# Second mixture of experts: eight experts in five runs of up to 128 slots, with units of 1792 columns

## The edit

Two experts of 64 slots are put into one run, side by side in TensorE's columns, each tile with its own expert's weights; the third large expert gets 96 slots (three tiles of 32) and shares a run with the one of 32. The five runs stand in three teams. A unit is 1792 hidden columns (two units for each expert), in four PSUM banks of 448. A piece is 1.8 MB, in runs of 7 KB (w1, w3) and 14 KB (w2) for each partition; there are nine places, eight in `ring` and one in the buffer of the layer norm's gains. Two middle buffers of 1792 columns serve a run, out of three. The three gate pieces of the closing layer go into freed places. The conditional second pass takes the third expert twice.

```diff
+RUN_F = 1792
+RUN_PIECE = 2 * RUN_F
+RUN_BLOCK = RUN_F // 4
+RUN_PLACES = 9
-        WIDTHS = ((CAP2, SMALL, SMALL), (CAP2, SMALL, SMALL), (CAP2, SMALL // 2))
-        RANKS = ((0, 3, 4), (1, 5, 6), (2, 7))
-        PARTS = [(f0, min(2 * 512, F2 - f0)) for f0 in range(0, F2, 2 * 512)]
+        RUNS = ((0,), (1, 2), (3,), (4, 5), (6, 7))
+        TEAMS = ((0, 1), (2, 3), (4,))
+        RANKS = (0, 3, 4, 1, 5, 6, 2, 7)
+        CAPS = (CAP2, SMALL, SMALL, CAP2, SMALL, SMALL, 96, 32)
+        NU = F2 // RUN_F
+            for team in TEAMS:
+                for u in range(NU):
+                    for what in ("w1", "w3", "w2"):
+                        for r in team:
+                            order += [(m, what, u, a) for a in range(4) for m in RUNS[r]]
+        SENT_FIRST = [v for v in EATEN if v[0] == 0][:RUN_PLACES]
+        SENT = SENT_FIRST + [v for v in EATEN if v not in SENT_FIRST]
+            for v in SENT_FIRST:
+                sp.wait_ge(*run_free(v))
+                run_piece(v, slice(0, 1))
             sp.wait_ge(*bl["dve"]("over"))
+            def rows_piece(r, what, u, a):
...
+                for m in RUNS[r]:
+                    pe.wait_ge(*piece_landed((m, what, u, a)))
...
+                for i in range(2):
+                    k = 2 * a + i
+                    for b in range(4):
+                        if k == 0:
+                            bank_free(r, what, u, b)
+                        for m, at, width in tiles_of(r):
+                            kw = {} if width == P else {"tile_position": (0, at)}
+                            ins = mm(ps[at:at + width, b, 0:RUN_BLOCK], run_x(r)[:, k, at:at + width],
+                                     w[m][:, i, b * RUN_BLOCK:(b + 1) * RUN_BLOCK], start=(k == 0), stop=(k == KD - 1), **kw)
...
+            def bank_free(r, what, u, b):
...
+                if what == "w3" and r == team[0]:
+                    pe.wait_ge(run_silu, fourth(team[-1], u, b))
+                elif what == "w3":
+                    pe.wait_ge(run_hid, fourth(team[0], u, b))
+                elif r != team[0]:
+                    pe.wait_ge(run_silu, fourth(team[0], u, b))
+                elif i > 0:
+                    pe.wait_ge(run_hTs, 4 * (i - 1) + b + 1)
...
+            def team_pe(g):
...
+                for u in range(NU):
+                    for r in team:
...
+                        for a in range(4):
+                            rows_piece(r, "w1", u, a)
...
+                        if u == 0 and r == team[0] and g > 0:
+                            team_scatter(g - 1)
+                    for r in team:
+                        for a in range(4):
+                            rows_piece(r, "w3", u, a)
+                    for r in team:
...
+                        run_turned(r, u)
+                        for a in range(4):
...
+                            down_piece(r, u, a)
```

More of the change, by code:

```diff
@@ L332, in build @@
         yg = cut(work, 4352, D)
[L334 to L343, removed]
+        x_ga, x_sc, x_scT = cut(work, 0, TT, 2, P), cut(work, 512, TT, 2, P), cut(work, 1024, 2, TT, P)
+        x_mid = [cut(work, 1536 + 1792 * i, 1792) for i in range(3)]
+        x_y = [cut(work, 6912 + D * i, D) for i in range(2)]
         at_rt = [0]
@@ L362, in build @@
         over, over8 = rt(1), rt(8)
-        tables, at_rt = work, [8192]
+        tables, at_rt = work, [8960]
         key, rank_e, rank_of, rev8, cap_of, count_of = (rt(E2) for _ in range(6))
@@ L420, in build @@
             sem("e_" + n) for n in ("sel", "gathered", "xg", "scT", "turned", "silu", "hidden", "hT", "hTs", "yg", "scattered", "added"))
[L421 to L424, removed]
+        run_rows, run_silu, run_hid, run_hTd, run_hTs, run_sel_w, run_sel, run_gath, run_xg, run_scT, run_y, run_scat, run_add = (
+            sem("run_" + n) for n in ("rows", "silu", "hidden", "hT", "hTs", "sel_w", "sel", "gathered", "xg", "scT", "y",
+                                      "scattered", "added"))
+        last_y = sem("last_y")
+        run_landed = [sem(f"run_landed_{n}") for n in range(RUN_PLACES)]
         more_done1, more_done2, more_added1 = sem("more_done1"), sem("more_done2"), sem("more_added1")
@@ L527, in halves @@
[L527 to L533, removed]
-            order = []
[L536 to L550, removed]
-            return order
@@ L553, in build @@
[L553 to L596, removed]
+            return MOE0 + N_EATEN - E2 * len(MOE) + MOE.index((what, u)) + 1
@@ new lines, in tiles_of, with side_of, team_of, rows_in_order @@
+        def tiles_of(r):
+            out = []
+            for m, at, n in slots_of_run(r):
+                w = n if n in (P, SMALL) else 32
+                out += [(m, at + w * i, w) for i in range(n // w)]
+            return out
+        def side_of(r):
+            return TEAMS[team_of(r)].index(r)
+        def team_of(r):
+            return [r in team for team in TEAMS].index(True)
+        def rows_in_order():
+            return [(r, what, u) for team in TEAMS for u in range(NU) for what in ("w1", "w3") for r in team]
@@ new lines, in runs_in_order, with pieces_in_order @@
+        def runs_in_order():
+            return [(r, u) for team in TEAMS for u in range(NU) for r in team]
+        def pieces_in_order():
+            order = []
+            for team in TEAMS:
[3 more added lines that the diff above has]
+                            order += [(m, what, u, a) for a in range(4) for m in RUNS[r]]
+            return order
+        ROWS_AT = {v: i for i, v in enumerate(rows_in_order())}
@@ new lines, in build @@
+        RUN_AT = {v: i for i, v in enumerate(runs_in_order())}
+        EATEN = pieces_in_order()
+        EATEN_AT = {v: i for i, v in enumerate(EATEN)}
+        SENT_FIRST = [v for v in EATEN if v[0] == 0][:RUN_PLACES]
+        SENT = SENT_FIRST + [v for v in EATEN if v not in SENT_FIRST]
+        PLACE_OF, TURN_OF = {}, {}
+        for i, v in enumerate(SENT):
+            PLACE_OF[v] = (7, 0, 1, 2, 3, 4, 5, 6, 8)[i] if i < RUN_PLACES else PLACE_OF[EATEN[i - RUN_PLACES]]
+            TURN_OF[v] = sum(PLACE_OF[w] == PLACE_OF[v] for w in SENT[:i])
@@ new lines, in build, with run_place, run_free @@
+        N_EATEN = len(EATEN)
+        LAST_ROWS = [v for v in EATEN if PLACE_OF[v] == RUN_PLACES - 1][-1]
+        ple_first, ple_gates = PLACE_OF[EATEN[N_EATEN - RUN_PLACES]], [PLACE_OF[v] for v in EATEN[N_EATEN - RUN_PLACES + 1:][:3]]
+        def run_place(i):
+            return lnp.rearrange("p n d -> p (n d)")[:, 0:RUN_PIECE] if i == RUN_PLACES - 1 else cut(ring, RUN_PIECE * i, RUN_PIECE)
+        def run_free(v):
+            i = SENT.index(v)
+            if i >= RUN_PLACES:
+                return used, MOE0 + (i - RUN_PLACES) + 1
+            at = PLACE_OF[v]
+            if at == RUN_PLACES - 1:
+                return bl["dve"]("ln1 1 1")
+            return used, MIX1 + (2, 2, 3, 4, 6, 6, 6, 0)[at]
@@ new lines, in piece_landed, with eaten, block_done, fourth @@
+        def piece_landed(v):
+            return run_landed[PLACE_OF[v]], 16 * (TURN_OF[v] + 1)
+        def eaten(r, what, u):
+            return used, MOE0 + EATEN_AT[RUNS[r][-1], what, u, 3] + 1
+        def block_done(r, what, u, b):
+            if b == 3:
+                return eaten(r, what, u)
+            return run_rows, 3 * ROWS_AT[r, what, u] + b + 1
+        def fourth(r, u, b):
+            return 4 * RUN_AT[r, u] + b + 1
+        def mid_buffers(r, u):
+            n, s = NU * team_of(r) + u, side_of(r)
+            return x_mid[(n + s) % 3], x_mid[(n + 2 * (1 - s)) % 3]
@@ L598, in read_dense, with run_x, selected @@
+        def run_x(r):
+            team = TEAMS[team_of(r)]
+            s = side_of(r)
+            return cut(xT[:, :, :].rearrange("p k s -> p (k s)"), 0, KD, len(team) * P)[:, :, s * P:(s + 1) * P]
+        def selected(r):
+            return RUNS[r][-1] + 1
         def read_dense(what, u):
@@ L791, in _ @@
-            sp.wait_ge(*bl["dve"]("over"))
[L792 to L795, removed]
-                        continue
[L797 to L802, removed]
+                    src = src[:, 2 * a:2 * a + 2, u * RUN_F:(u + 1) * RUN_F]
@@ new lines, in run_piece @@
+                    dst = dst.rearrange("p (k f) -> p k f", f=RUN_F)
+                sp.dma_start(dst, src).then_inc(run_landed[PLACE_OF[v]], 16)
+            for v in SENT_FIRST:
+                sp.wait_ge(*run_free(v))
+                run_piece(v, slice(0, 1))
+            sp.wait_ge(*bl["dve"]("over"))
+            for team in TEAMS:
+                members = [m for r in team for m in RUNS[r]]
+                which = {0: slice(0, 1)} if 0 in members else {}
+                for v in SENT[RUN_PLACES:]:
+                    if v[0] not in members:
+                        continue
+                    sp.wait_ge(*run_free(v))
+                    if v[0] not in which:
+                        which[v[0]] = ranked(order_i[0:1, v[0]:v[0] + 1])
```

(203 more changed lines are left out.)

457 lines of the change are left out of this document (77 added, 380 removed).

## The program it belongs to

```python
def swiglu(h, w1, w3, w2):
    return (jax.nn.silu(h @ w1) * (h @ w3)) @ w2

def moe_swiglu(h, w_router, w1, w3, w2):
    B, S, D = h.shape                      # 1, 256, 1024
    t = h.reshape(B * S, D)
    logits = (t @ w_router).astype(jnp.float32)
    top_vals, top_idx = lax.top_k(logits, TOP_K)      # TOP_K = 2
    top_w = jax.nn.softmax(top_vals, axis=-1)
    gates = jnp.sum(jax.nn.one_hot(top_idx, N_EXPERTS_2, dtype=jnp.float32) * top_w[..., None],
                    axis=1).astype(h.dtype)
    out = jnp.zeros_like(t)
    for e in range(N_EXPERTS_2):
        out = out + gates[:, e:e + 1] * swiglu(t, w1[e], w3[e], w2[e])
    return out.reshape(B, S, D)
```

## Where the time went without the edit

| | before |
|---|---|
| three executions, median | 1852.3 us (1850.29 to 1853.62) |
| span of the profiled execution | 1847.9 us |
| TensorE matmul busy | 1727.2 us, 93% |
| VectorE, ScalarE busy | 444.1 us, 197.5 us |
| granted TensorE clock, mean | 0.976 |
| HBM read | 543.51 MB, 295 GB/s over the span |
| last piece of the experts issued | 1777.6 us after the span's start |
| last w2 matmuls of the experts begin | 1796.5 us |

### One profiled run, no edit

The page is one execution under the profiler, slowest core; times in us unless marked ns, Lnnn a source line. Parts: engine busy times, 40 slices in busy tenths (PEclk is TensorE's granted clock), DMA queues, the critical chain, the costliest instruction groups (busy, mean ns, idle before and its releaser), DMA issues.

```text
span 1847.9 us, 21680 instructions
## 1 busy us (share of the span) xinstructions
PE 1727.2 (93%) x9492; PEld 914.1 (49%) x9492; DVE 444.1 (24%) x772; ACT 197.5 (11%) x332; POOL 40.4 (2%) x126
## 2 busy tenths in 40 slices
PE   8989997777999999999999999999999999999988
PEld 6679564343854444548563333354333334444443
DVE  2776531112632000037340010110101001100003
ACT  2352111111121000010210000000000000000011
POOL 4002000000000000000000000000000000000000
PEclk9999999899999999999999999999999999999999
DMA  7031659999665332452388999999999999999991
GB/s 278 4 137 73 252 240 421 422 422 405 233 237 182 137 137 68 147 205 67 141 318 337 409 417 409 417 397 409 417 409 417 409 417 397 411 413 414 408 394 41
DMA packets 136508, 548.24 MB, mean 297 GB/s; under 512 B 7585, under 2 KB 12818, under 8 KB 109282
## 3 DMA queue, kind: packets, MB, share of 16 engines
q1 hardware_dynamic: 133280, 540.67, 74.0%
q0 software_dynamic: 1664, 5.05, 0.8%
q10 hardware_dynamic: 1474, 1.19, 0.2%
HBM read 543.51 MB, written 1.05 MB: 295 GB/s over the span
## 4 chain that ended last, share of the span: by engine, by line
PE 74%; DMA 14%; DVE 6%; SPq 2%; ACT 1%; issue 1%; ACTq 0%; DVEq 0%
PE ps L2127 15%; PE ps L2134 10%; DMA ring<-in_w_down 7%; PE ps L2168 7%; DMA ring<-in_exp_w 6%; PE ps L2176 5%; PE ps L2010 4%; PE ps L1984 4%; PE ps L2025 4%; PE ps L1882 3%; PE ps L1835 3%; PE ps L1774 2%; PE ps L1954 2%; PE ps L1922 2%; PE ps L1665 1%; PE ps L1546 1%
## 5 line engine op out<-in xcount | busy, mean ns | idle before, releaser
L2127 PE MATMUL ps<-ring,xT 128*128 128x512 f32 x592 | 258.4, 594 | 3.5 <-DMA ring<-in_exp_w 2.6
L2134 PE MATMUL ps<-ring,xT 128*64 128x512 f32 (+3 forms) x1312 | 193.2, 480 | 3.1 <-DMA ring<-in_exp_w 3.1
L2127 PEld LDWEIGHTS ps<-ring,xT 128*128 128x128 f32 x592 | 111.3, 190 | 144.8 <-issue 138.9
L3072 DVE TENSOR_TENSOR work<-work,ps 128x512 f32<-128x512 f32 (+3 forms) x32 | 38.3, 1197 | 475.8 <-PE ps L2127 341.1
L2168 PE MATMUL ps<-ring,work 128*128 128x512 f32 x320 | 144.4, 609 | 8.0 <-DMA ring<-in_exp_w 4.5
L2134 PEld LDWEIGHTS ps<-ring,xT 128*64 128x64 f32 (+1 forms) x1312 | 73.5, 127 | 114.9 <-issue 97.4
L2168 PEld LDWEIGHTS ps<-ring,work 128*128 128x128 f32 x320 | 61.5, 195 | 87.0 <-issue 83.9
L2176 PE MATMUL ps<-ring,work 128*64 128x512 f32 (+1 forms) x576 | 96.2, 523 | 1.9 <-DVE work L3082 1.9
L1265 ACT ACTIVATE work<-ps 128x512 f32<-128x512 f32 (+3 forms) x32 | 21.1, 660 | 718.0 <-PE ps L2127 401.5
L1835 PE MATMUL ps<-xT,ring 128*128 128x256 f32 x384 | 86.3, 389 | 0.0
L1752 PE MATMUL ps<-ring,work 128*32 128x256 f32 x944 | 61.2, 414 | 20.4 <-DMA ring<-in_w_up 19.3
(11 more groups left out here) (540 smaller groups left out, 1674.2 us busy)
## 6 DMA issues: line engine op xcount, KB each, us to landing
ring<-in_exp_w SPq DMA_DIRECT2D x147, 2048.0 KB, 23.6
work<-in_exp_w SPq DMA_DIRECT2D x21, 2048.0 KB, 23.6
ring<-in_w_down SPq DMA_DIRECT2D x32, 1024.0 KB, 18.8
ring<-in_w_up SPq DMA_DIRECT2D x31, 1024.0 KB, 19.1
ring<-in_dense_w SPq DMA_DIRECT2D x15, 2048.0 KB, 8.1
ring<-in_w_gate SPq DMA_DIRECT2D x28, 1024.0 KB, 17.5
ring<-in_w_in SPq DMA_DIRECT2D x6, 2048.0 KB, 13.8
ring<-in_w_in SPq DMA_DIRECT2D x8, 1104.0 KB, 15.4
```

The costliest lines, as they stand in the source:

```text
L2127: ins = mm(ps[:, bank + b, :], slots_k(m, k), w[:, i, b * 512:(b + 1) * 512], start=start, stop=stop)
L2134: ins = mm(ps[n * j:n * (j + 1), bank, 0:c], slots_k(m, k), columns, start=start, stop=stop, tile_position=(0, n * j))
```

## Expected

The prediction took DMA and TensorE as nearly coinciding limits, with TensorE holding the first two teams. 25 us less from DMA, with 8 to 10 us given back, left about 17 us: 1835 us, range 1813 to 1860 us.

## Timing with the edit

New time over old: 0.9929, so faster.

The changed kernel takes 1834.89 us (median of 5 executions, 1834.11 to 1837.98) beside 1852.30 us of the kernel before (5 executions). The medians lie 17.4 us apart, a quotient of 0.9906; the ratio on record is not this quotient but 0.9929, 95% interval [0.9907, 0.9950], a gain of 13 us with an interval of 9 to 17 us. The profiled execution took 1834.11 us, its span is 1832.3 us, 15.6 us shorter than that of the kernel before.

The account below looks back on a forecast made before the run.

Parts of the forecast that it names:

- two terms of its sum: Expert stage: 25 us less from faster DMA with longer runs, and 8 to 10 us given back for TensorE and the ring.
- The two limits nearly coincide: Stretch at 1130 us: DMA engines at 1.03 with 407 GB/s while TensorE is 100% busy at full clock.
- TensorE's saving of 37 us: Last group: 5 full-width experts' work instead of 5.25, about 37 us less, where TensorE waits for weights anyway.
- 420 to 423 GB/s by a fixed cost per run: Expert weight transfers: 7 and 14 KB runs estimated at 420 to 423 GB/s, about 835 us, 25 us less.
- gives back 8 to 10 us: First two teams: TensorE holds them at 325 to 335 us each; ring sometimes full, sometimes empty, costing 8 to 10 us.
- About 17 us in the expert stage, the tail as it is: Expert stage: about 17 us gained after the give-back; the tail behind it stays unchanged.
- More is on its way before the order of the experts is known: Early loads: all nine early pieces belong to the known expert, so more is sent before the order is known.
- The way to a slower kernel: Four PSUM banks: TensorE waits 4 us more in ten run-units, DMA gain lost, about 1875 us; slower by over 0.2%: 0.22.

## Looking back

### Why the prediction came out where it did

The main cause of the measured gain (17.4 us between the medians, 13 us by the ratio) is the length of the DMA runs, the contiguous pieces in which the weights go to each partition. The weights of the second experts are 352.3 MB, and the DMA engines are full from about 1030 us to the end of that stage in both kernels; with 7 and 14 KB runs in place of 2, 4 and 8 KB they move 419 instead of 411 GB/s. With the w1 and w3 runs cut to 3.5 KB and all else of the change kept, the rate was 412 GB/s and the time that of the kernel before (ratio 0.9998 [0.9983, 1.0014]); with as many transfers but 7 KB runs the gain stayed (0.9905).

The forecast of 1835 us beside 1834.89 us measured is in part luck: two terms of its sum were too large and cancel, and 4 us of the shorter span lie outside the stage to which it gave the whole gain. Point by point:

- *The two limits nearly coincide, and TensorE's saving of 37 us lies where it waits for weights anyway.* The outcome is right, the reason given is not: in the kernel before, TensorE was idle for 12.0 of the 216.7 us of the last group, 3.1 us of that for weights. The saving is worth nothing because the DMA engines are full there (share 1.02). With 37 us of TensorE work put back into the last team, that team took 211.5 us beside 211.1, and the kernel 1836.49 us at the ratio 0.9928 against 0.9929 of the change.
- *420 to 423 GB/s by a fixed cost per run, 25 us less.* The mechanism is right and the term is too large. The stretches run at 419 (7 KB) and 427 GB/s (14 KB), and the mean from 1030 to 1760 us is 421 where TensorE had less to do, against 411 before: 352.33 MB at these are 837 and 857 us, 20 us less and not 25. The prediction's base was a little low (410). Its rate was a little above its own rows: a fixed cost per run through 387 GB/s at 2 KB and 411 for the mix of 4 and 8 KB gives 419 for the mix of 7 and 14 KB.
- *TensorE needs 325 to 335 us for each of the first two teams, holds them, and gives back 8 to 10 us.* The step is right in kind and mis-sized: TensorE was busy for 311.0 and 308.1 us there, and at 421 GB/s the transfers of a team, three eighths of all, take 314 us. With 84 us of TensorE's work left out there (96 of the w2 products), the two teams took 622.5 instead of 627.9 us, and the kernel 1831.19 us, ratio 0.9911 [0.9891, 0.9931]: some 3 us less, not resolved from zero, while TensorE's waits rose from 2 to 59 us. By the rates it is 841 us at 419 GB/s instead of 837 at 421. So 4 to 5 us were given back, about half of what was forecast.
- *About 17 us in the expert stage, the tail as it is.* The forecast's own terms leave 15 to 17 us, and the two terms as measured leave 16. The stage became only 11.5 us shorter, the start came 1.5 us earlier and the tail became 2.6 us shorter, for a reason that was not traced. Up to 1030 us both kernels move the same (268 and 269 GB/s from 870 us), so the longer runs can only act on what is left. The last piece of the experts was issued at 1777.6 us before and landed 14.7 us later; after, it was issued at 1746.3 us and landed 29.8 us later. Counted from the first w1 product, it lands 14.7 us sooner, and 3.2 us of that are lost behind it: TensorE needs 9.3 us from there to the end of the stage, nearly all of it for w2 products at a granted clock of 0.67, and needed 6.1.
- *More is on its way before the order of the experts is known.* It was, and gained nothing: the first team became 5 us longer. From 870 to 1030 us the kernel before and the kernel after move the same:

```profile
870.00:1030.00 160.00, 153.40 (x688) 83.77 (x688) 51.76 (x125) 20.18 (x27) 0.00 (x0) 0.98 0.69 268
```

```profile
870.00:1030.00 160.00, 148.12 (x669) 85.43 (x669) 42.85 (x114) 22.30 (x32) 0.00 (x0) 0.96 0.69 269
```

  The last number is GB/s. After, 151 against 43 GB/s move from 910 to 930 us, but 250 against 392 from 950 to 970 us: five of the nine places hold pieces of the first expert's w3 and w2, which are read only after the pair's w1, so the pair's first pieces come late, and TensorE waits 6.5 us for weights between 935 and 1000 us; in the kernel before it waits for none in the first team. That the order of the pieces is the reason is read from the program; no run tries another order.
- *The way to a slower kernel, 4 us in each of ten run-units through the four PSUM banks.* It did not come. From 1000 to 1800 us TensorE waits 4.3 us for VectorE in the transposes and w2 products; its w1 and w3 products wait there for neither ScalarE nor VectorE.

### What to carry to other kernels

Where a stage is bound by DMA, read the rate in each stretch against the length of its runs before counting matmuls: here 7 KB moved 2.5% more than 4 KB, and 37 us of TensorE work were worth nothing. An engine that is 100% busy beside a full DMA share may still not be the limit: taking work away from it shows what it holds, and putting work in shows what a saving is worth. Read the granted clock beside such a trial: here it fell from 0.99 to 0.95 with work taken out and rose from 0.93 to 0.98 with work put in, so the busy time changed by less than the work. A larger early load need not gain: here most of what was sent first was not what was read first.

### What the runs showed of the hardware

Rate by length of run (the contiguous piece for one partition), each in a stretch of one kind of weight: 387 GB/s (2 KB), 405 (3.5 KB), 409 (4 KB), 419 to 420 (7 KB), 421 (8 KB), 427 (14 KB). Worked out from the points at 3.5 and 14 KB, a run costs its bytes at 435 GB/s and about 10 ns on its engine besides; this estimate gives 385, 409, 419 and 421 GB/s for 2, 4, 7 and 8 KB, within 2 GB/s of what was measured. Where the 10 ns arise, the runs do not show. The Trainium skill, "DMA: Bandwidth & Descriptors", section "Specifications", names 435 GB/s as the ceiling of the fabric into SBUF; the limit worked out here agrees with it. The same table of the Trainium skill names 512 B as the least transfer for line rate; here 2 KB runs stay 9% under the 427 GB/s of 14 KB, and the measurement decides.

In the last team TensorE's granted clock falls after a wait. The last two groups of w2 products, of the kernel after (start, length, idle before), and the windows over the first, the wait and the second:

```profile
1765.67 6.22 PE L2126 MATMUL ps<-ring,work 128*32 128x512 f32 x56 [2.37 <-DMA ring<-in_exp_w]
1776.22 9.17 PE L2126 MATMUL ps<-ring,work 128*32 128x512 f32 x56 [4.33 <-DMA ring<-in_exp_w]
```

```profile
1765.67:1771.89 6.22, 6.21 (x56) 2.05 (x56) 0.00 (x0) 0.00 (x0) 0.00 (x0) 1.00 0.99 412
1771.89:1776.22 4.33, 0.00 (x0) 0.03 (x1) 0.00 (x0) 0.00 (x0) 0.00 (x0) 0.91 1.01 407
1776.22:1785.39 9.17, 9.17 (x56) 2.38 (x56) 0.00 (x0) 0.00 (x0) 0.00 (x0) 0.67 0.97 386
```

The same 56 records take 6.22 us at a granted clock of 1.00 and, after 4.33 us without work, 9.17 us at 0.67, which lies between the two levels of 1.2 and 2.4 GHz: part of the stretch ran at each. These last products stand behind the last transfer, so the 3 us lie on the path that sets the end. In the four other kernels measured with this last team the same group took 7.50 to 9.01 us after a wait of 3.84 to 4.33 us. What a higher clock there would bring in time was not measured.
